# Attention block on eight cores: model inputs of two k steps in one stream piece

### What is the reference?

```python
def hybrid_layer(x, c, w_in, w_out, cmp_pe, cmp_w1, cmp_w2, w_ada, b_ada, ln_g, ln_b, rel_bias):
    B, S, _ = x.shape                                    # 1, 512, 1024
    shift, scl, gate = jnp.split(c @ w_ada + b_ada, 3, axis=-1)
    h = x * (1 + scl[:, None]) + shift[:, None]
    qa, ka, va, za, qb, kvb, gb, zb = jnp.split(h @ w_in, IN_OFFSETS, axis=-1)
    ...
    o_a = dilated_attention(heads(qa, H_A) * qscale, heads(ka, H_A), heads(va, H_A), rel_bias[:, :H_A].T)
    ...
    k_c, v_c, k_s, v_s, k_w, v_w = [heads(t, G_B) for t in jnp.split(kvb, 6, axis=-1)]
    kc = compress(k_c, cmp_pe[0], cmp_w1[0], cmp_w2[0])
    vc = compress(v_c, cmp_pe[1], cmp_w1[1], cmp_w2[1])
    ...
    o_b = nsa_attention(q_b, kc, vc, k_s, v_s, k_w, v_w, jax.nn.sigmoid(gb), tbl_b)
    ...
    y = jnp.concatenate([o_a * jax.nn.silu(za), o_b * jax.nn.silu(zb)], axis=-1) @ w_out
    return layer_norm(ALPHA * x + (1 + gate[:, None]) * y, ln_g, ln_b)
```

### Which lines change?

The piece `x` of step 0 holds the inputs of k = 0, stored without padding: 64 rows of the stream piece hold 128 rows of 2 KB, one after the other. The inputs of k = 1 and 2, of 3 and 4, and of 5 and 6 share one piece each, with 4 KB rows, loaded in steps 1, 3 and 5. The last piece, in step 7, is a tensor of each core's own: the inputs of k = 7 beside the core's own columns, again with 4 KB rows; the separate transfer of `xo` is gone, and so is its place in the tile lg. Within a step the order stays: `ash`, `p1`, `x` where there is one, `asc`. The stream has 4 pieces fewer, so the later pieces sit in other ring slots and wait for other pieces; an `x` piece is free when both its k steps (and the own columns) have been used.

```diff
--- before.py
+++ after.py
@@ -68,7 +68,11 @@
 STREAM = []
 for _k in range(KT):
 
-    STREAM += [(u, _k) for u in (("ash", "p1", "x", "asc") if _k else ("ash", "asc", "p1", "x"))]
+    STREAM += [("ash", 0), ("asc", 0), ("p1", 0), ("x", 0)] if not _k else [("ash", _k), ("p1", _k)]
+    if _k % 2:
+        STREAM += [("x", (_k + 1) // 2)]
+    if _k:
+        STREAM += [("asc", _k)]
 STREAM += [("ka", m) for m in range(2)] + [("q", k) for k in range(KT)]
 for _m in range(4):
     STREAM += [("va", _m), ("w1", 2 * _m), ("w1", 2 * _m + 1)] + [("gate", g) for g in ((), (0, 1), (2, 3, 4), (5, 6, 7))[_m]]
@@ -110,7 +114,15 @@
     return sum(evac_on_act(m) == evac_on_act(n) for m in range(n + 1))
 
 
-def build(nc, stream, xo_in, xres_in, cols_in, crow, bgate, gbw_in, w2_in, ln_g, ln_b, consts, rows, out):
+def input_at(k):
+
+    return (k + 1) // 2, 0 if k == 0 else SEQ * ((k - 1) % 2)
+
+
+X_END = {0: 1, 1: 3, 2: 5, 3: 7, 4: KT}
+
+
+def build(nc, stream, xlast, xres_in, cols_in, crow, bgate, gbw_in, w2_in, ln_g, ln_b, consts, rows, out):
     with ExitStack() as ctx:
         def sb(name, cols, dt=F32, parts=P):
             return ctx.enter_context(nc.sbuf_tensor(name, [parts, cols], dt))
@@ -183,7 +195,6 @@
         bn, mcol, var, dsq, sd, rstd = (lnst[:, a:b] for a, b in ((0, 12), (12, 13), (13, 14), (14, 15), (15, 16), (16, 17)))
 
 
-        xo = lg[:, 0:KT * OWN].rearrange("p (k t) -> p k t", k=KT)
         gacc = c_bc
         c_row = pt[0:1, 5 * SEQ:5 * SEQ + D]
         hid_rows = h_full[:, 0:2 * CMP_HID]
@@ -230,7 +241,7 @@
         C_BANK, WARM_BANK = 4, 6
         P1_BANKS = (4, 5, 6, 7, 2, 3, 1, 0)
 
-        small_in, c_in, own_in, gbw_sem, late_in = (sem(n) for n in ("small_in", "c_in", "own_in", "gbw_in", "late_in"))
+        small_in, c_in, gbw_sem, late_in = (sem(n) for n in ("small_in", "c_in", "gbw_in", "late_in"))
         raw_in = [sem(f"raw_in{b}") for b in range(NRAW)]
         early_in = [sem(f"early_in{n}") for n in range(EARLY)]
         row_out, t_in, t_act, t_pool, w2_loaded, res_in, out_done = (
@@ -313,8 +324,10 @@
 
             kind, m = STREAM[n]
             if kind == "x":
-                eng.wait_ge(hh_set, m + 1)
-                eng.wait_ge(hf_set, m + 1)
+                eng.wait_ge(hh_set, X_END[m])
+                eng.wait_ge(hf_set, X_END[m])
+                if m == 4:
+                    eng.wait_ge(own_set, 1)
             elif kind in ("ash", "asc"):
                 eng.wait_ge(ada_set, 2 * m + (1 if kind == "ash" else 2))
             elif kind == "gate":
@@ -376,16 +389,17 @@
             def load(n):
                 if n >= EARLY + NRAW:
                     raw_free(sp, n - NRAW)
-                cols_of = slice(0, SEQ if STREAM[n][0] == "x" else PC)
-                sp.dma_start(slot(n)[:, cols_of], stream[n][:, cols_of]).then_inc(landing(n), 16)
+                if STREAM[n] == ("x", 0):
+                    sp.dma_start(slot(n)[:, 0:SEQ], stream[n, 0:HD].rearrange("a (b c) -> (a b) c", b=2))\
+                        .then_inc(landing(n), 16)
+                else:
+                    sp.dma_start(slot(n), xlast if STREAM[n] == ("x", 4) else stream[n]).then_inc(landing(n), 16)
 
             after_q = PLACE["q", 7] + 1
             sp.dma_start(c_row.rearrange("p (a b) -> p a b", a=16), crow.rearrange("(a b) -> a b", a=16)[None])\
                 .then_inc(c_in, 16)
             for n in range(after_q):
                 load(n)
-                if n == PLACE["asc", KT - 1]:
-                    sp.dma_start(xo, xo_in).then_inc(own_in, 16)
                 if n == PLACE["ka", 0]:
                     sp.dma_start(gbw, gbw_in).then_inc(gbw_sem, 16)
                 if n == 13:
@@ -559,7 +573,8 @@
                 nc.scalar.activation(c_bc[:, 512 * half:512 * half + 512], bank(C_BANK + half), ACT.Copy).then_inc(cb_set, 1)
             for k in range(KT):
                 split_hi(k)
-                src = landed(act, ("x", k))[:, 0:SEQ]
+                piece, at = input_at(k)
+                src = landed(act, ("x", piece))[:, at:at + SEQ]
                 act.wait_ge(ada_set, 2 * k + 2)
                 scaled(hhv[:, k, :], src, k).then_inc(hh_set, 1)
                 if k >= 2:
@@ -664,7 +679,7 @@
                     nc.vector.tensor_copy(trow, ps[0:16, 0:TROW]).then_inc(row_set, 1)
 
 
-            dve.wait_ge(own_in, 16)
+            xo = landed(dve, ("x", 4))[:, SEQ:PC].rearrange("p (k t) -> p k t", k=KT)
             dve.wait_ge(ada_set, 2 * KT)
             link(nc.vector.tensor_tensor(HO, xo, ss[:, 8:16].unsqueeze(2).to_broadcast([P, KT, OWN]), ALU.mult))
             nc.vector.tensor_tensor(HO, HO, ss[:, 0:8].unsqueeze(2).to_broadcast([P, KT, OWN]), ALU.add)\
@@ -1255,7 +1270,9 @@
             o = (0 if kind == "ash" else D) + P * m
             return w_ada[:, o:o + P].T
         if kind == "x":
-            return np.concatenate([xt[:, m], np.zeros((P, PC - SEQ), np.float32)], axis=1)
+            if m == 0:
+                return np.concatenate([xt[:, 0].reshape(HD, PC), np.zeros((HD, PC), np.float32)])
+            return np.concatenate([xt[:, 2 * m - 1], xt[:, 2 * m] if m < 4 else np.zeros((P, SEQ), np.float32)], axis=1)
         if kind == "p1":
             return first[:, m]
         if kind == "ka":
@@ -1300,7 +1317,7 @@
         mask = np.tile((own[core] >= CMP_LEN - 1).astype(np.float32), 2)[:, None]
         maps.append({
             **shared,
-            "in_xo": np.ascontiguousarray(blocks(xo.T)).reshape(P, KT * OWN),
+            "in_xlast": np.concatenate([x.T[7 * P:], np.ascontiguousarray(blocks(xo.T)).reshape(P, KT * OWN)], axis=1),
             "in_xres": np.concatenate([xo[:, :512], xo[:, 512:]]),
             "in_cols": np.concatenate([a["c"][0].reshape(KT, P).T, b_ada[:D].reshape(KT, P).T,
                                        b_ada[D:2 * D].reshape(KT, P).T, pe_cols, mask], axis=1),
@@ -1313,7 +1330,7 @@
     aps = {n: nc.dram_tensor(n, v.shape, F32, kind="ExternalInput").ap() for n, v in maps[0].items()}
     rows = nc.dram_tensor("bias_rows", (16, TROW), F32, kind="Internal").ap()
     out = nc.dram_tensor("out", (P, 512), F32, kind="ExternalOutput").ap()
-    build(nc, aps["in_stream"], aps["in_xo"].rearrange("p (k t) -> p k t", k=KT), aps["in_xres"], aps["in_cols"],
+    build(nc, aps["in_stream"], aps["in_xlast"], aps["in_xres"], aps["in_cols"],
           aps["in_c"], aps["in_bgate"], aps["in_gbw"], aps["in_w2"], aps["in_ln_g"], aps["in_ln_b"], aps["in_consts"],
           rows, out)
     r = run_bass_kernel_spmd(nc, maps, core_ids=list(range(CORES)))
```

### What did one profiled run look like?

How to read it: one execution, slowest core, us unless ns; L and a number is a source line. 1 busy time by engine, 2 the same in 40 slices (tenths; PEclk the granted TensorE clock), 3 DMA queues, 4 the chain that set the end, 5 groups by cost and what they waited for, 6 DMA issues and landing times.

```text
span 158.5 us, 2334 instructions; the slowest of 8 cores (154.8 to 158.5 us)
## 1 busy us (share of the span) xinstructions
PE 146.5 (92%) x884; PEld 101.2 (64%) x884; DVE 82.5 (52%) x148; ACT 66.1 (42%) x100; POOL 41.1 (26%) x37
## 2 busy tenths in 40 slices
PE   6997869999989979999999999999999999999940
PEld 4475658877868858873387677585765544475720
DVE  0068758667567554980215133409474963662084
ACT  3324264264164168112137328357499724144000
POOL 6503030230230230000040604707999500000000
PEclk9999999999999999999999999999999999999995
DMA  6799999999999999999976999999999999600002
GB/s 60 238 244 300 302 320 345 338 286 277 335 364 275 299 337 359 359 306 308 300 313 201 306 254 276 350 343 354 336 366 343 331 310 312 124 10 4 0 0 68
DMA packets 13248, 41.80 MB, mean 264 GB/s; under 512 B 1650, under 2 KB 2162, under 8 KB 13236
## 3 DMA queue, kind: packets, MB, share of 16 engines
q1 hardware_dynamic: 12452, 40.39, 79.8%
q10 hardware_dynamic: 784, 1.26, 3.4%
HBM read 41.34 MB, written 0.30 MB: 263 GB/s over the span
## 4 chain that ended last, share of the span: by engine, by line
PE 63%; DMA 25%; DVE 6%; SPq 2%; ACT 2%; issue 1%; DVEq 0%; ACTq 0%
DMA raw<-in_stream 19%; PE ps L931 9%; PE ps L848 8%; PE ps L850 7%; PE ps L849 7%; DMA before_kt<-in_stream 6%; PE ps L885 5%; PE ps L1077 5%; PE ps L1023 4%; PE ps L1182 4%; PE ps L1040 2%; PE ps L881 2%; PE ps L983 2%; DVE raw L647 2%; SPq L380 1%; PE ps L1054 1%
## 5 line engine op out<-in xcount | busy, mean ns | idle before, releaser
L450 POOL TENSOR_TENSOR h_lo<-h_full,h_hi 128x512 fp32r<-128x512 f32 x8 | 10.5, 1317 | 42.7 <-ACT h_full L555 42.7
L637 DVE TENSOR_TENSOR raw_lo<-raw,w_hi 128x1024 fp32r<-128x1024 f32 x9 | 11.8, 1311 | 15.4 <-ACT w_hi L487 15.4
L462 POOL TENSOR_TENSOR c_bc<-raw,c_bc 128x1024 f32<-128x1024 f32 x7 | 17.0, 2427 | 8.2 <-ACT raw L539 7.8
L931 PE MATMUL ps<-raw,ho 128*64 128x512 f32 x64 | 15.2, 602 | 0.0
L730 DVE CUSTOM_DVE_ANT_0 lg<-ps,tb 128x512 f32<-128x512 f32 x12 | 8.2, 689 | 13.3 <-PE ps L983 6.2
L501 ACT ACTIVATE lg<-lg,small 128x512 f32<-128x512 f32 x12 | 8.7, 721 | 13.8 <-DVE small L730 13.7
L487 ACT ACTIVATE w_hi<-raw 128x1024 fp32r<-128x1024 f32 x11 | 11.6, 1057 | 5.3 <-DMA raw<-in_stream 5.0
L555 ACT ACTIVATE h_hi<-raw,small 128x512 fp32r<-128x512 f32 x6 | 4.9, 815 | 20.3 <-DVE small L647 20.3
L848 PE MATMUL ps<-w_hi,h_hi 128*128 128x512 f32 x32 | 13.2, 414 | 0.0
L885 PE MATMUL ps<-h_lo,w_hi 128*128 128x512 f32 x48 | 13.2, 393 | 0.0
L850 PE MATMUL ps<-w_hi,h_lo 128*128 128x512 f32 x32 | 12.5, 392 | 0.0
(11 more groups left out here) (177 smaller groups left out, 274.6 us busy)
## 6 DMA issues: line engine op xcount, KB each, us to landing
raw<-in_stream SPq DMA_DIRECT2D x64, 512.0 KB, 15.5
before_kt<-in_stream SPq DMA_DIRECT2D x3, 512.0 KB, 7.3
tb<-in_stream SPq DMA_DIRECT2D x3, 512.0 KB, 11.4
raw<-in_stream SPq DMA_DIRECT2D x6, 256.0 KB, 15.0
tb<-bias_rows ACTq DMA_DIRECT2D x4, 272.0 KB, 10.2
before_kt<-in_stream SPq DMA_DIRECT2D x1, 256.0 KB, 10.2
tb<-in_stream SPq DMA_DIRECT2D x1, 256.0 KB, 12.4
lg<-in_xo SPq DMA_DIRECT2D x1, 256.0 KB, 15.3
```

The source lines that it names most:

```text
L450: nc.gpsimd.tensor_tensor(hlv[:, k, :], h_full[:, SEQ * (k % 2):SEQ * (k % 2) + SEQ], hhv[:, k, :].bitcast(F32), ALU.subtract).then_inc(hl ...
L462: nc.gpsimd.tensor_tensor(gacc[:, :], slot(PLACE["gate", m]), gacc[:, :], ALU.add).then_inc(gate_used, 1)
L637: nc.vector.tensor_tensor(part(1, n), src, part(0, n).bitcast(F32), ALU.subtract).then_inc(lo_dve, 1)
L931: ins = mm(bank(b)[OWN * half:OWN * half + OWN, :], HO[:, k, :], piece[:, 512 * half:512 * half + 512], start=k == 0, stop=k == KT - 1)
```

### How long did it take before?

| quantity | value |
| --- | --- |
| time, median of 3 runs | 161.88 us (160.69 to 178.39) |
| the profiled execution's own time | 160.28 us |
| span of its slowest core (core 2) | 158.5 us |
| spans of all cores | 154.8 (core 7) to 158.5 us |
| PE busy | 146.5 us (92%) |
| DVE / ACT / POOL busy | 82.5 / 66.1 / 41.1 us |
| stream queue q1 | 12,452 packets, 40.39 MB, 79.8% of the 16 DMA engines' span |
| all DMA, mean over the span | 264 GB/s |
| chain that ended last | PE 63%, DMA 25%, DVE 6%, SPq 2%, ACT 2% |

### What did the forecast say?

The first 60 us were taken as bound at the edge between input stream and TensorE. Of 4.3 us idle, nearly all of 1.6 us plus some 0.2 us goes: 1.8 us, from 161.9 to 160.1 us, range 158.0 to 162.2.

### What happened to the run time?

New time over old: 0.9872, so faster.

| | before | after |
| --- | --- | --- |
| median time | 161.75 us (4 runs) | 159.31 us (4 runs) |
| ratio after / before | | 0.9872, 95% interval 0.9826 to 0.9917 |
| profiled execution: its time, its span | 160.28 us, 158.5 us | 159.79 us, 158.0 us (core 3) |
| spans of its cores | 154.8 to 158.5 us | 155.8 to 158.0 us |

The kernel is 1.3% faster: clear of the measurement's uncertainty, less than 2%. Run again on another chip beside the kernel before, it was 0.988 of it (0.983 to 0.9931). The two executions that were profiled are only 0.5 us apart, so their traces show about a quarter of the 2 us by which the kernels differ.

What follows compares the result with a forecast made beforehand.

Steps and rivals of the forecast that it cites:

- The sum: Front: nearly all of 1.6 us of TensorE's idle time, plus some 0.2 us from the dense first piece: 1.8 us.
- TensorE's idle time is all there is to gain, and what the front gains passes to the end: First 60 us, slowest core: 4.3 us idle is the most to gain, TensorE's work the floor; gains reach the end nearly whole.
- a 2 KB row takes about the time of a 4 KB row: Input transfers: estimated from 354 against 276 GB/s at full DMA engines; each piece that disappears saves up to 1.5 us.
- three pieces disappear ahead of the last scale piece, so it lands up to 4.5 us sooner: Input stream: the separate inputs of k = 2, 4 and 6 go, each saving up to 1.5 us before the last scale piece.
- the wait before k = 1 stays, the late ones go: TensorE's 1.7 us wait before k = 1 stays, its scale piece following one input piece; nearly all of 1.6 us elsewhere goes.
- counter-case: Rows cost by bytes: second input delays k = 1's scale, own columns k = 7's, 0.75 us each; time 163.4 us.

### Why was the prediction right in its number and wrong about the main cause?

**Main cause.** The gain comes mainly from where the inputs lie in memory. In the kernel before each input piece was the first half of every 4 KB row: 2 KB read, 2 KB skipped. With the eight pieces stored dense and nothing else changed, the kernel took 0.9928 of the time before (0.9892 to 0.9965); the whole change takes 0.9872 (0.9826 to 0.9917). The half-used rows split the memory's bandwidth unevenly between the two cores of a pair (0 and 1, 2 and 3, ...): in the traced execution 245 GB/s against 379 from 8 to 12 us, both with full DMA engines, and 313 against 322 after the change. Over windows of 4 us from 8 to 60 us the two differ by 53 GB/s on the mean before, 16 after, and 16 with dense pieces alone, while the mean rate of a core is 325, 323 and 318. The core that falls behind sets the time: TensorE waits there for h_hi, the scaled inputs of a k step. Its late waits in the old slowest core's trace, 1.4 us before k = 3, 5 and 7 together, are not there after the change on that core. Over 12 runs of the kernel before on one chip (and 3 of the changed kernel) the cores of a pair were 3.1 us apart and the slowest core took 159.2 us; with the change they were 1.3 us apart and the slowest took 157.3 us.

**A second, smaller part is the long rows, or the fewer transfers.** With each shared piece fetched in two transfers of 2 KB rows, the cores of a pair are as even (0.9 us apart), but the mean core takes 156.8 us, as before the change (156.9), and not 155.8; the slowest takes 157.9 us. So of the 1.9 us by which the slowest core got faster on that chip, 1.3 are there without the long rows, with an even split at an unchanged mean, and 0.6 come with the long rows. The second figure is uncertain as a difference of slowest cores, but as one of mean cores it is clear: eight runs at 156.4 to 157.2 us against seven at 155.6 to 156.2 us. How the long rows help is not shown.

**The number.** Forecast were 160.1 us in a range of 158.0 to 162.2, from 161.9; measured were 159.31 from 161.75. The sum was 1.8 us, the measured difference 2.4 us by the medians, and 2.1 us by the ratio (1.3% of 161.75). That they lie so near is in part luck: the sum was put down to fewer rows, which account for about a third of what was measured, and the even split, which it did not have, made up the rest.

**The step "TensorE's idle time is all there is to gain, and what the front gains passes to the end" held in its second half; the first half held only on the core that it was read from.** TensorE on the old slowest core was idle 4.3 us between 12 and 60 us. The last step's products began at 57.15 us there and at 56.57 us on the slowest core after. The span ended 101.4 us later in both. The first half had no term for TensorE's clock: on three other cores before, and on four after, it fell for a part of the front (granted 0.86 to 0.89 from 12 to 24 us), and one k step took some 1.6 us longer, all of it busy time. So the busy time was not a floor on every core.

**The step "a 2 KB row takes about the time of a 4 KB row" failed.** It compared a stretch with 276 GB/s with one of 354 on the core that was losing the split. Its neighbour moved 347 GB/s in the first and 260 in the second: what was read as the price of rows was the neighbour's share. On a chip that held TensorE's clock at 0.83 in the front, 2 KB rows for the inputs and 4 KB rows padded with zeros moved the same 329 GB/s. And with each shared piece fetched again in two transfers of 2 KB rows the changed kernel took 0.9918 of the time before (0.9872 to 0.9964), so by the medians (159.92 us beside 159.28, with 161.1 before) two thirds of the gain do not need long rows.

**The step "three pieces disappear ahead of the last scale piece, so it lands up to 4.5 us sooner" failed with it.** The bytes did not move faster: mean over the eight cores from 24 to 60 us 328 GB/s before, 323 after. Packets fell by 576 and the share of the DMA engines' time that they took did not (79.8% and 80.4%). The last scale piece's reduction began at 54.89 us on the slowest core before and at 54.31 us on that after.

**The step "the wait before k = 1 stays, the late ones go" held in kind.** The mean wait of the eight cores before k = 2 and later fell from 0.76 to 0.46 us (0.23 us in a second trace of the changed kernel). The wait before k = 1 did not stay but grew, from 0.66 to 1.00 us on the mean (1.42 us in the second trace). The mechanism that the prediction gave as its counter-case, the second input of 256 KB ahead of the scale piece, costs 0.8 us of transfer at 323 GB/s and fits that, but the order was not tested at full clock in the changed kernel.

**What the prediction did not weigh.** It read one core and never set it beside its neighbour. Both it and its counter-case priced bytes and rows; neither asked which addresses are read. The Trainium skill, "HBM Reference", Specifications (TRN2), says that the two cores of a pair share a memory domain of about 716 GB/s. The trace agrees with the sharing: before the change cores 2 and 3 moved 354 + 260 = 614 GB/s in one stretch and 276 + 347 = 623 in the next, and from 24 to 60 us 318 + 336 = 654 before and 321 + 320 = 641 after. All of these are below that figure, and what one core gained the other lost.

**Rivals.** A longer reach of the ring was ruled out: with the release waits of the kernel before put back for the late k steps, the first later key pieces and the queries, the changed kernel took 159.04 us beside 159.28. The order alone was ruled out: in the kernel before it gave 1.008 (1.0036 to 1.0123), with the cores of a pair 3.8 us apart and 239 GB/s against 356 on one pair. There two transfers of half-used rows follow each other. Short rows at a stride of 4 KB do not make the split by themselves: with the same order, and each transfer of 2 KB out of every 4 KB followed at once by that of the other half, the cores of a pair differ by 19 GB/s and 0.9 us. Nor does it take dense pieces: in the kernel before with its padding read too they differ by 15 GB/s and 0.9 us, at a lower clock of TensorE where the kernel before shows 2.1 us. What these have in common, against the kernel before, is that no half of a 4 KB row stays unread.

**What stays open.** Why half-used rows favour one core of a pair is not shown; which one wins changes from run to run, and within one. The merged transfer of the own columns was not tried alone, nor the order with dense pieces. Dense pieces account for 0.7% and the whole change for 1.3%, measured on different chips, and the 0.7% is soft: there the 11 runs of the kernel before that the ratio counts took 159.65 to 161.93 us, and five more with a like clock, which it does not count, 162.4 to 163.2 us. With them the means are 161.6 us for the kernel before and 159.7 us with dense pieces, 1.2% less, and the order alone is 0.4% slower instead of 0.8%. With dense pieces alone the mean core got faster too, from 157.4 to 156.6 us, at no higher rate; that part is not explained.

### What carries over to other kernels?

Where a piece is shorter than its slot, store it dense in memory instead of padding each row: here that alone was worth 0.7%, with the same bytes and row size. Reading the padding too evens the split as well, but moves 2 MB more: 173.2 us against 171.7, both at a lower clock of TensorE. On a kernel on all cores, read the bandwidth of both cores of a pair before putting a price on a transfer; if one has 245 GB/s and its neighbour 379 at full DMA share, the question is who gets the memory, not how many descriptors there are. And when TensorE waits only 1 to 2 us in a stage, a faster stream can give little more than that, plus what the clock lost by the wait (1.6 us in the case below). Where the slowest core varies too much from run to run to tell two kernels apart, compare the mean over the eight cores as well.

### What did the hardware show that was not expected?

The uneven split between neighbours, above all: from 8 to 12 us 227 GB/s against 375 on cores 6 and 7 in the kernel with the new order alone, both at a DMA share of 1.01, and 288 against 300 in the kernel before with dense pieces alone. A full DMA share says nothing of the rate.

A second thing is left in the changed kernel. Here is core 3 of the kernel after, TensorE in order of time (start us, us, instruction, count, idle time before it and what ended it). The first two lines belong to step k = 0, the next two to k = 1, the last two to k = 2:

```profile
13.19 0.74 PE L896 MATMUL ps<-w_hi,h_hi 128*128 128x256 f32 x4 [1.10 <-ACT h_hi L569]
13.76 1.54 PE L900 MATMUL ps<-h_hi,w_hi 128*128 128x512 f32 x6
...
21.29 1.22 PE L896 MATMUL ps<-w_hi,h_hi 128*128 128x256 f32 x4 [2.27 <-ACT h_hi L569]
22.31 2.67 PE L900 MATMUL ps<-h_hi,w_hi 128*128 128x512 f32 x6
...
28.54 0.64 PE L896 MATMUL ps<-w_hi,h_hi 128*128 128x256 f32 x4
29.01 1.55 PE L900 MATMUL ps<-h_hi,w_hi 128*128 128x512 f32 x6
```

After the wait of 2.27 us the same ten products take 1.22 and 2.67 us instead of 0.74 and 1.54, and the granted clock of the stretch from 12 to 24 us is 0.89, which means part of it at the lower of the two levels (1.2 GHz). Step k = 1 lasts 28.54 - 21.29 = 7.25 us; the cores that waited less than 1.5 us before it took 5.6 to 5.8 us. So the wait costs its 2.3 us and some 1.6 us more. Before the change the like happened to three cores at k = 0 (cores 0, 4 and 6, after waits of 1.1 to 1.4 us): the granted clock from 12 to 24 us is 0.86, and the step takes 7.4 us.
